# Gate projections of the first layer in fp32 on the weight pieces as loaded

### Which function is being tuned?

```python
# layer 0; D_MODEL = 1024, TOK_WIDTH = 768, X_WIDTH = 256, all float32
h = rms_norm(x, ln_mix[0])
proj = h @ a_w_in[0]                                  # 1024 x (768 gate u | 768 v | 256 xq)
z = gelu(proj[..., :1536])
u, v = z[..., :768], layer_norm(z[..., 768:])         # P2, P3 give u; P0, P1 give xq and v
tok = u * (spatial weights @ v + bias)
kv = rms_norm(mem, ln_mem[0]) @ w_mem_kv[0]           # M0
cross = softmax(rms(xq) @ rms(k).T / 8) @ v_mem
x = x + concatenate([tok, cross]) @ a_w_out[0]        # OUT0
x = x + square(relu(rms_norm(x, ln_mlp[0]) @ w_up[0])) @ w_down[0]      # UP0, DN0
# layer 1: windowed attention instead of the gating, the same MLP
```

### Which lines change?

The four pieces of P2 and the two of P3 are no longer split. VectorE adds `xg_hi` and `xg_lo` once into `xg0` (1024 columns), and TensorE multiplies it in fp32 with the pieces as loaded. The list of splits goes from 92 to 86 pieces, and the pieces of OUT0 follow M0 in it. The raw buffers of P2 and P3 are free when TensorE has used them.

```diff
-SPLITS = [n for n in NAMES if POS["#" + n] < POS["DN0_1"]]
+WHOLE = ("P2", "P3")
+LAST_SPLIT = sum(POS["#" + n] < POS["DN0_1"] for n in NAMES)
+SPLITS = [n for n in NAMES[:LAST_SPLIT] if n.split(".")[0] not in WHOLE]
-LATE = (N_SPLIT + RAW + LOAD) // LOAD
+LATE = (LAST_SPLIT + RAW + LOAD) // LOAD
...
             def make_hi(h, name):
-                wait_loaded(act, h)
+                wait_loaded(act, PIECES[name][0])
                 if h >= SPLIT:
-                    wait_used(act, NAMES[h - SPLIT])
+                    wait_used(act, SPLITS[h - SPLIT])
...
# ScalarE
-            splits.through("P3.0")
+            splits.through("OUT0_1.0")
             act.wait_ge(sums_ready, 2)
             root(n0_ss[:, XH:], n0_ss[:, XH:], 1.0 / HD)
-            splits.through("P3.1")
+            splits.through("OUT0_0.1")
...
-            splits.through("OUT0_0.0")
+            splits.through("OUT0_1.1")
...
-            splits.through("OUT0_1.1")
+            splits.through("OUT0_0.2")
...
# VectorE
             splits.through("M0.2")
+            dve.tensor_tensor(xg0, xg_hi[:].bitcast(F32), xg_lo[:].bitcast(F32), ALU.add).then_inc(xg0_made, 1)
             release(dve.tensor_copy(y_a[:, 0:N - XW], ready("A0", True)[:, 0:N - XW]), "A0")
...
-            splits.through("P2.3")
+            splits.through("OUT0_1.0")
...
-            splits.through("P3.1")
+            splits.through("OUT0_0.1")
...
+            dve_read("P3", True)
             mem_keys(0)
...
-            splits.through("OUT0_0.0")
+            splits.through("OUT0_1.1")
...
-            splits.through("OUT0_1.0")
+            splits.through("OUT0_0.2")
             dve_read("P3", True)
             gate("SV_1", 2)
-            splits.through("OUT0_1.1")
+            splits.through("OUT0_1.2")
...
# TensorE
-            end(project3(xg_hi, xg_lo, open_turn("P2"), names("P2"), True, True), "P2")
+            def project_whole(xT, o, pieces):
+                for name in pieces:
+                    w = as_loaded(name)
+                    ks, n = PIECES[name][1:]
+                    for i, k in enumerate(ks):
+                        ins = pe.matmul(o[:, 0:n], xT[:, k, :], w[:, i, :], start=k == 0, stop=k == KT - 1)
+                    used(ins, name)
+                return ins
+
+            pe.wait_ge(xg0_made, 1)
+            end(project_whole(xg0, open_turn("P2"), names("P2")), "P2")
             gate = open_turn("P3")
-            project3(xg_hi, xg_lo, gate, names("P3", 0, 1), True, False)
+            project_whole(xg0, gate, names("P3", 0, 1))
...
-            end(project3(xg_hi, xg_lo, gate, names("P3", 1), False, True), "P3")
+            end(project_whole(xg0, gate, names("P3", 1)), "P3")
```

More of the change, by code:

```diff
@@ L183 @@
 NP = len(NAMES)
-SPLITS = [n for n in NAMES if POS["#" + n] < POS["DN0_1"]]
+WHOLE = ("P2", "P3")
+LAST_SPLIT = sum(POS["#" + n] < POS["DN0_1"] for n in NAMES)
+SPLITS = [n for n in NAMES[:LAST_SPLIT] if n.split(".")[0] not in WHOLE]
 N_SPLIT = len(SPLITS)
 NTH_SPLIT = {n: i for i, n in enumerate(SPLITS)}
-assert SPLITS == NAMES[:N_SPLIT]
 LAST_OF = {"P0.5": "A0", "P1.3": "A1", "M0.3": "M0_1", "MK.1": "MK_1", "MV.1": "MV_1", **ENDS_WIDE}
@@ L359, in build @@
         probsT = first.carve(XH * MEM)
+        xg0 = kmemT[:].rearrange("p h (a n) -> p (h a) n", a=MEM // P)
         mem_sq = work[:, D:D + KT * MEM].rearrange("p (k m) -> p k m", k=KT)
@@ L428, in build @@
             sem(n) for n in ("ones_set", "fold_set", "mem_squared", "x_squared"))
-        mem1_scaled = sem("mem1_scaled")
+        mem1_scaled, xg0_made = sem("mem1_scaled"), sem("xg0_made")
         root_done, r_ready, mem_r_ready = sem("root_done"), sem("r_ready"), sem("mem_r_ready")
@@ L520, in make_lo @@
             eng.wait_ge(w_hi_done, h + 1)
-            eng.tensor_tensor(part(w_lo, h % SPLIT, name), part(w_raw, raw_slot(h), name),
+            eng.tensor_tensor(part(w_lo, h % SPLIT, name), part(w_raw, raw_slot(PIECES[name][0]), name),
                               part(w_hi, h % SPLIT, name).bitcast(F32), ALU.subtract).then_inc(w_lo_done, 1)
@@ L619, in make_hi @@
             def make_hi(h, name):
-                wait_loaded(act, h)
+                wait_loaded(act, PIECES[name][0])
                 if h >= SPLIT:
-                    wait_used(act, NAMES[h - SPLIT])
-                act.activation(part(w_hi, h % SPLIT, name), part(w_raw, raw_slot(h), name),
+                    wait_used(act, SPLITS[h - SPLIT])
+                act.activation(part(w_hi, h % SPLIT, name), part(w_raw, raw_slot(PIECES[name][0]), name),
                                ACT.Copy).then_inc(w_hi_done, 1)
@@ L1221, in piece @@
             def piece(name):
-                h = PIECES[name][0]
+                h = NTH_SPLIT[name]
                 pe.wait_ge(w_lo_done, h + 1)
```

### What did one profiled run look like?

The page is one execution under the profiler, slowest core; times in us unless marked ns, Lnnn a source line. Parts: engine busy times, 40 slices in busy tenths (PEclk is TensorE's granted clock), DMA queues, the critical chain, the costliest instruction groups (busy, mean ns, idle before and its releaser), DMA issues.

```text
span 307.1 us, 3488 instructions; the slowest of 8 cores (301.7 to 307.1 us)
## 1 busy us (share of the span) xinstructions
PE 270.8 (88%) x1273; PEld 175.8 (57%) x1273; DVE 171.9 (56%) x278; ACT 156.6 (51%) x246; POOL 1.5 (1%) x7
## 2 busy tenths in 40 slices
PE   4799999898999999999999999987999999655562
PEld 4368668566788888888888845963333333111110
DVE  0689999989799999996999215264011000000001
ACT  2599982866798888899987033483100000000000
POOL 0000000000000000010000000000000000000000
PEclk9999999999999999999999999999999999999999
DMA  7999999999989999999999999999999999999951
GB/s 130 329 332 328 339 312 347 335 343 299 333 281 284 316 348 343 340 343 344 344 323 355 340 314 343 349 330 348 340 351 330 352 342 336 308 311 299 302 218 35
DMA packets 16080, 96.66 MB, mean 315 GB/s; under 512 B 1920, under 2 KB 2432, under 8 KB 5824
## 3 DMA queue, kind: packets, MB, share of 16 engines
q1 hardware_dynamic: 16064, 96.45, 95.1%
HBM read 96.18 MB, written 0.26 MB: 314 GB/s over the span
## 4 chain that ended last, share of the span: by engine, by line
PE 52%; DMA 24%; DVE 14%; SPq 4%; issue 2%; ACT 1%; DVEq 0%; ACTq 0%
DMA w_raw<-in_W 17%; PE bank L1272 11%; PE bank L1236 11%; PE bank L1238 10%; PE bank L1237 10%; DMA w_raw_late<-in_W 7%; DVE w_lo L521 4%; PE bank L1550 3%; SPq L554 2%; PE bank L1524 2%; PE bank L1482 1%; DVE hid_lo L885 1%; DVE work L975 1%; DVE work L981 1%; DVE small L902 1%
## 5 line engine op out<-in xcount | busy, mean ns | idle before, releaser
L521 DVE TENSOR_TENSOR w_lo<-w_raw,w_hi 128x1024 fp32r<-128x1024 f32 (+1 forms) x92 | 106.0, 1195 | 5.9 <-ACT w_hi L623 5.6
L623 ACT ACTIVATE w_hi<-w_raw 128x1024 fp32r<-128x1024 f32 (+1 forms) x92 | 92.7, 1040 | 11.2 <-PE bank L1238 8.2
L1236 PE MATMUL bank<-w_hi,xg_hi 128*128 128x512 f32 (+1 forms) x96 | 38.0, 396 | 2.0 <-DVE w_lo L521 1.6
L1236 PE MATMUL bank<-w_hi,hid_hi 128*128 128x512 f32 x96 | 38.5, 401 | 0.7 <-issue 0.6
L1238 PE MATMUL bank<-w_lo,hid_hi 128*128 128x512 f32 x96 | 37.5, 390 | 0.0
L1237 PE MATMUL bank<-w_hi,hid_lo 128*128 128x512 f32 x96 | 37.5, 390 | 0.0
L1237 PE MATMUL bank<-w_hi,xg_lo 128*128 128x512 f32 (+1 forms) x96 | 36.6, 382 | 0.0
L1238 PE MATMUL bank<-w_lo,xg_hi 128*128 128x512 f32 (+1 forms) x96 | 36.6, 381 | 0.0
L1272 PE MATMUL bank<-w_raw,hid 128*64 128x512 f32 x72 | 17.4, 601 | 13.8 <-DMA w_raw<-in_W 13.8
L1201 DVE SCALAR_TENSOR_TENSOR x<-bank,small,x 128x256 f32<-128x256 f32 x2 | 0.9, 480 | 47.5 <-PE bank L1272 47.5
L1272 PE MATMUL bank<-w_raw,xg 128*64 128x512 f32 x104 | 23.4, 596 | 0.0
(11 more groups left out here) (218 smaller groups left out, 293.3 us busy)
## 6 DMA issues: line engine op xcount, KB each, us to landing
w_raw<-in_W SPq DMA_DIRECT2D x65, 1024.0 KB, 14.2
w_raw_late<-in_W SPq DMA_DIRECT2D x14, 1024.0 KB, 24.5
w_raw<-in_W SPq DMA_DIRECT2D x8, 512.0 KB, 30.7
w_raw_late<-in_W SPq DMA_DIRECT2D x6, 512.0 KB, 22.0
w_raw<-in_W SPq DMA_DIRECT2D x2, 768.0 KB, 12.4
w_raw<-in_W SPq DMA_DIRECT2D x4, 256.0 KB, 8.3
memT<-in_memT_d SPq DMA_DIRECT2D x1, 1024.0 KB, 16.2
w_raw<-in_rows_d SPq DMA_DIRECT2D x1, 768.0 KB, 27.8
```

What stands on the lines that cost most here:

```text
L521: eng.tensor_tensor(part(w_lo, h % SPLIT, name), part(w_raw, raw_slot(h), name), part(w_hi, h % SPLIT, name).bitcast(F32), ALU.subtract).t ...
L623: act.activation(part(w_hi, h % SPLIT, name), part(w_raw, raw_slot(h), name), ACT.Copy).then_inc(w_hi_done, 1)
L1236: pe.matmul(o, hi, wh, start=start, stop=False)
```

### What were the times without the change?

| what | before |
|---|---|
| time, median of 3 | 310.03 us |
| the profiled execution, its time | 308.99 us |
| span of its slowest core | 307.1 us |
| PE, DVE, ACT busy | 270.8, 171.9, 156.6 us |
| read from HBM | 96.18 MB, 314 GB/s over the span |
| chain that ended last | PE 52%, DMA 24%, DVE 14%, SP queue 4% |

### What did the forecast say?

Bound by a chain mostly through VectorE from about 28 to 72 us, later by DMA. Roots 8 us late, gating 7, less about 1 before the transposes: OUT0 and UP0 6 late, so 310 + 6 = 316 us, range 312.0 to 319.5.

### Did it help?

Change in run time: +1.9%.

The change makes the kernel slower: 1.019 of the time before, 95% interval 1.0139 to 1.0241. On 309.98 us that is 315.9. The two undisturbed runs took 313.91 and 316.57 us; the median of all six, 323.23 us, holds four in which some cores ran at a lower granted clock, and those are left out of the ratio.

The account below looks back on a forecast made before the run.

Parts of the forecast that it names:

- The two loads of OUT0 land at 49.3 and 55.4 us: ScalarE, splits before P1's and AS's GELUs: P1's GELU starts at 51.3 us, the three later splits end at 56.4.
- The roots of AS's layer norm begin 8 us late, gating 7: Second layer norm to spatial matmuls: roots at about 59.7 instead of 51.64 us, spatial matmuls at about 67.2 instead of 60.32.
- Both waits as steps of the sum: ScalarE: stands until the first OUT0 load at 49.3 us, then three more splits, the last from the load landing at 55.4.
- VectorE saves a split between the roots and gating: VectorE, roots to spatial matmuls: the split at 56.23 us goes, so 8 us late becomes 7.
- The gap before the cross-attention's transposes gives back about 1 us: Between gating and OUT0: the gap absorbs about 1 us, leaving OUT0 and UP0 late by 6 us.
- fp32 adds about 2 us on TensorE, within its wait: TensorE: fp32 costs about 2 us more, hidden within its wait.
- DMA has no reserve there, idles nearly as long again, and the end moves with UP0: DMA: buffers behind OUT0 and UP0 come free as late, and the end moves with it, 310 + 6 = 316 us.
- the slices from 77 to 100: Page slices, 77 to 100 us, where DMA is not near saturation because raw buffers come free too late.
- The strongest contrary case: Queued DMA requests bridge the stall, early OUT0 splits free buffers, VectorE's saved 6 us show: 309 us; within 1%: 0.14.

### Why was the prediction right?

The prediction was 316 us, in a range from 312 to 319.5; measured was 1.019 of 310.0, which is 315.9 us. The path was right. That the number met so closely is luck in part: three of its steps had sizes that were wrong and cancelled, and the measured interval alone spans 314.3 to 317.5 us.

**Main cause.** Splits are made in order, and the change lets splits of OUT0 take the place of gate pieces in front of the GELUs of P1 and AS (AS are the values v of 64 further rows, which the spatial product, the gating, reads as well). Those pieces are still on their way: ScalarE waits until the load has landed, the layer norm of AS and everything behind it is late, gating and UP0 begin 6.1 us later (OUT0 5.9), buffers come free late, and DMA, which sets the end, stands idle for 10.1 us instead of 2.6 between 40 and 100 us. What binds are the three splits between the GELUs of P1 and AS. The kernel before with nothing added but the waits for these loads took 5.8 us more (310.4 against 304.6 us, the mean span of the cores whose granted clock was above 0.97, here called the mean core span), as much as the change (310.0). With the splits moved behind the GELUs the rest of the change took 2.2 us more.

**Point by point.**

- *The two loads of OUT0 land at 49.3 and 55.4 us and hold up P1's GELU and the GELUs of AS.* Right: in the trace after, the GELU of P1 began at 53.0 us on the slowest core (51.3 forecast) and the splits in front of AS ended at 58.2 (56.4 forecast); that core began its work 2 us later than the traced core before.
- *The roots of AS's layer norm begin 8 us late, gating 7.* Right in kind, too large: 6.6 and 6.1 us, counted on each core from the start of squaring mem, mean of eight.
- *Both waits as steps of the sum.* The sum rested on the last load alone, and rightly: moving P1's GELU ahead of the splits left the ratio at 1.02, and moving only those of AS ahead gave 1.006. The three splits in front of AS are the cost. The 12 us wait in front of P1 left alone moved gating by 0.3 us, because TensorE was late there as well.
- *VectorE saves a split between the roots and gating, so one microsecond comes back.* Half of it came: the roots are 6.6 late and gating 6.1. On the slowest core the roots led to the transposes of the keys in 4.65 us, as before, and from there to gating it took 3.49 us instead of 4.03. TensorE worked through that stretch without a pause, 1.73 us of it for the last fp32 product of P3, so it held up gating and not VectorE. With fewer waits this showed in full: in two kernels of which only one waited in front of P1's GELU, and neither between P1's and AS's, roots 7.1 us apart differed by 0.3 us at gating.
- *The gap before the cross-attention's transposes gives back about 1 us.* This step failed. OUT0 to UP0 took 16.5 us before and 16.7 after, and TensorE waited longer in front of these transposes (before, then after):

```profile
71.89 1.09 PE L1461 MATMUL bank<-tabs,work 128*128 128x128 f32 x8 [0.79 <-DVE work L1068]
80.42 1.09 PE L1476 MATMUL bank<-tabs,work 128*128 128x128 f32 x8 [1.02 <-DVE work L1072]
```

  The errors cancelled: 1.4 us too much at the roots, and given back 0.5 too much ahead of gating and 1 too much here, so that 6 us for UP0 came out as measured (6.1).
- *fp32 adds about 2 us on TensorE, within its wait.* P2 took 7.0 us for its eight blocks of 512 columns, where eight times three passes at 0.227 us take 5.4; that part was hidden behind the waits, the last product of P3 was not quite (1.73 us to the next matmul, 1.54 before).

```profile
51.36 7.03 PE L1386 MATMUL bank<-w_raw,kmemT 128*128 128x512 f32 x16
```

  The Trainium skill, "FP8 and Floating Point Precision", section "TensorE Precision Notes", has true fp32 as four passes through the array; 7.0 us are 3.9 passes of 0.227 us to a block, which agrees.
- *DMA has no reserve there, idles nearly as long again, and the end moves with UP0.* Right in effect. DMA idled 7.5 us more; in the profiled executions 1.4 us came back between UP0 and the end and the mean core span rose by 4.5, over all spans above that clock by 5.4. But most of it fell from 62 to 78 us, ahead of the slices from 77 to 100 that the prediction called thin: the pair of buffers that P3 holds came free at 68 us and the pair that gating opens at 75.
- *Not seen at all:* on VectorE the sum xg0 stands in front of mem's squares. TensorE waits 1.45 us there (0.31 before), and on some cores its clock then falls. In the change this is hidden, since moving the sum alone behind those squares gained nothing (ratio 1.022); it shows once the waits are gone.

The strongest contrary case, that DMA's queue and the freed VectorE would bridge the stall for 309 us, needed the waits away: with splits and sum both later the ratio was 1.0017 (0.9982 to 1.0052), so even then six splits less brought no gain that shows, and the mean core span was still 1.6 us above before.

**Open.** With the splits alone moved the kernel took 1.0091, with the sum moved as well 1.0017. By the mean core span the step between them is smaller, from 2.2 to 1.6 us above before, so what the sum costs is 0.6 us by one measure and 2.3 by the other. UP0 began only 0.1 us earlier on the cores whose clock had not fallen and 1.7 on the three whose clock had. Whether those three cores make the whole difference was not tried, and the two kernels ran on different chips. In the one profiled execution their spans have a mean of 307.2 us, the three others with a clock above 0.97 one of 307.0, so the end does not show what they lost at UP0. Neither was the cost of the longer held buffers measured by itself; the last ratio bounds it, together with fp32 and less what fewer splits give back, to about 0.5%.

### What carries over to other kernels?

When pieces are taken out of an in-order pipeline of preparation, the pieces behind them move up, and each engine meets them earlier than their loads land: check, for every place where work is prepared ahead, when the data of the new next piece arrives, from issue and landing in the trace. The wait to look for is not the longest (12 us in front of P1's GELU cost 0.3 us at gating, since TensorE was late by then for another reason) but the last one on the way to work that frees buffers. Where DMA sets the end and has just enough free buffers, a delay in the middle comes out at the end nearly whole (6.1 us late there, 4.5 to 5.4 us at the end), and work saved on an engine brings nothing where another holds up the next step (six splits less, and still no gain).

### What did the hardware show that was not expected?

A short gap can lower the clock on some cores and not on others. In the kernel with only the splits moved, the same idle time of TensorE in front of the squares of mem was followed by a fall of the granted clock to 0.50, the level of 1.2 GHz, on three of eight cores, and these were 1.5 us later at UP0; the other five kept 1.00. It is not one execution's chance: in each of the four kernels with a gap of 1.42 to 1.46 us there, the change among them, the clock fell behind it on three of eight cores of the profiled execution, and in each of the four with 0.28 to 0.33 us (the kernel before, that with only the waits added, and the two with the sum moved) on none. Which cores it hits changed from kernel to kernel, and why these is open. In the change itself the matmuls behind that gap are slower in the same way, here on the slowest core, whose granted clock was 0.50 from 47.0 to 49.4 us and where fp32r passes start 0.43 us apart instead of 0.23:

```profile
44.95 0.58 PE L1352 MATMUL bank<-ones,work 128*128 128x1 f32 x4 [1.45 <-DVE work L984]
...
48.12 0.63 PE L1241 MATMUL bank<-w_hi,hid_lo 128*128 128x512 f32 x1
48.55 0.63 PE L1242 MATMUL bank<-w_lo,hid_hi 128*128 128x512 f32 x1
48.98 0.63 PE L1240 MATMUL bank<-w_hi,hid_hi 128*128 128x512 f32 x1
```

The clock of TensorE has two levels, 1.2 and 2.4 GHz, in the Trainium skill, "TensorE: Matmul & The Clock Gate", section "What's actually happening"; the starts 0.43 us apart at 0.50 and 0.23 us apart at 1.00 agree with them.
